# Reordered joins, the last product's weights split ahead, and an add by VectorE into PSUM under TensorE's accumulation

**Profiler page.** One profiled execution on the slowest core, in us unless ns is written; L12 is line 12 of the kernel. 1 busy time (PEld: TensorE's weight loads), 2 busy tenths in 40 slices (PEclk: granted clock), 3 DMA queues, 4 the chain that ended last, 5 costly groups with the idle time before them and its releaser, 6 DMA issues.

```text
span 740.0 us, 9850 instructions
## 1 busy us (share of the span) xinstructions
PE 714.3 (97%) x3744; PEld 609.5 (82%) x3744; DVE 581.2 (79%) x729; ACT 432.1 (58%) x570; POOL 70.9 (10%) x93
## 2 busy tenths in 40 slices
PE   6999999999999999999999999999999999999993
PEld 5778878888888898888898888888887888888872
DVE  3499978888798888987897977898887974466667
ACT  4754466656766657666756666665677433243551
POOL 0000000110020110011110011020000000001000
PEclk9999999999999999999999999999999999999997
DMA  8954525666747756657566666656744326467956
GB/s 295 389 154 111 161 73 159 167 172 180 175 114 171 194 149 174 172 153 171 168 143 174 177 151 163 179 122 188 181 151 143 113 70 191 138 192 210 316 192 256
DMA packets 39120, 128.59 MB, mean 174 GB/s; under 512 B 4385, under 2 KB 5409, under 8 KB 38433
## 3 DMA queue, kind: packets, MB, share of 16 engines
q1 hardware_dynamic: 32016, 102.78, 42.0%
q0 software_dynamic: 6912, 25.17, 19.5%
q10 hardware_dynamic: 144, 0.01, 0.0%
HBM read 123.74 MB, written 4.19 MB: 173 GB/s over the span
## 4 chain that ended last, share of the span: by engine, by line
PE 77%; DVE 11%; ACT 5%; issue 3%; DMA 2%; SPq 1%; POOL 1%; DVEq 0%; POOLq 0%; ACTq 0%
PE ps L1733 33%; PE ps L1735 17%; PE ps L1672 8%; PE ps L1673 8%; PE ps L1671 8%; DMA x_rows<-x 2%; DVE raw_lo L1038 2%; DVE mix L1075 1%; PE ps L1763 1%; PE ps L1761 1%; ACT w_hi L618 1%; DVE a_ops L1107 1%; DVE a_ops L1105 1%; DVE mix L1577 1%; DVE a_ops L1290 1%
## 5 line engine op out<-in xcount | busy, mean ns | idle before, releaser
L1733 PE MATMUL ps<-a_ops,w_hi 128*128 128x512 f32 x1120 | 394.4, 396 | 2.5 <-ACT p_neg L716 1.6
L1735 PE MATMUL ps<-a_ops,raw_lo 128*128 128x256 f32 x1120 | 314.0, 280 | 0.0
L1733 PEld LDWEIGHTS ps<-a_ops,w_hi 128*128 128x128 f32 x1120 | 210.0, 187 | 51.3 <-issue 2.4
L1038 DVE TENSOR_TENSOR raw_lo<-raw,w_hi 128x1024 fp32r<-128x1024 f32 x155 | 188.0, 1219 | 33.8 <-ACT w_hi L618 32.5
L1735 PEld LDWEIGHTS ps<-a_ops,raw_lo 128*128 128x128 f32 x1120 | 211.7, 189 | 0.4
L618 ACT ACTIVATE w_hi<-raw 128x1024 fp32r<-128x1024 f32 x155 | 163.4, 1055 | 65.1 <-PE ps L1735 61.4
L1671 PE MATMUL ps<-w_hi,a_ops 128*128 128x512 f32 x176 | 68.8, 391 | 0.8 <-DVE raw_lo L1451 0.8
L1673 PE MATMUL ps<-w_hi,a_ops 128*128 128x512 f32 x176 | 68.7, 390 | 0.0
L1626 POOL DMA_DIRECT2D raw<-w_heads x40 | 34.9, 872 | 306.3 <-DMA raw<-w_heads 298.8
L1451 DVE TENSOR_TENSOR raw_lo<-raw,w_hi 128x1024 fp32r<-128x1024 f32 x27 | 33.1, 1224 | 32.3 <-ACT w_hi L952 32.3
L1672 PE MATMUL ps<-raw_lo,a_ops 128*128 128x512 f32 x136 | 53.0, 389 | 0.0
(11 more groups left out here) (197 smaller groups left out, 996.2 us busy)
## 6 DMA issues: line engine op xcount, KB each, us to landing
raw<-w_heads SPq DMA_DIRECT2D x100, 512.0 KB, 4.7
raw<-w_heads POOLq DMA_DIRECT2D x40, 512.0 KB, 6.9
raw<-w_out SPq DMA_DIRECT2D x35, 512.0 KB, 4.8
raw<-w_v SPq DMA_DIRECT2D x15, 512.0 KB, 10.1
mix<-xT SPq DMA_DIRECT2D x16, 256.0 KB, 10.0
x_rows<-x SPq DMA_DIRECT2D x4, 1024.0 KB, 14.3
raw_more<-w_out SPq DMA_DIRECT2D x6, 512.0 KB, 5.9
out<-mix SPq DMA_DIRECT2D x6, 512.0 KB, 2.7
```

The lines of the kernel that those rows point to most:

```text
L1038: dve.tensor_tensor(raw_slot(raw_lo, slot), raw_slot(raw, slot), hi_slot(g).bitcast(F32), ALU.subtract).then_inc(w_split, 1)
L1733: pe.matmul(dst, hi[:, w], a_ops[:, a:a + SEQ], start=k == 0 and p in (0, 1, 5), stop=False, skip_group_check=True)
L1735: mm = pe.matmul(dst[:, HALF:SEQ], lo[:, w], a_ops[:, a:a + HALF], start=False, stop=k == KH - 1, skip_group_check=True)
```

**Timings so far.**

| | before |
|---|---|
| time of the profiled execution | 741.75 us |
| its span | 740.0 us |
| TensorE busy | 714.3 us (97%) |
| VectorE busy | 581.2 us (79%) |
| ScalarE busy | 432.1 us (58%) |
| one split of 1024 columns, VectorE (L1451) | 1224 ns |
| one split of 1024 columns, ScalarE (L952) | 1057 ns |
| TensorE busy in 725 to 741 us | 2.40 us |
| VectorE busy in 725 to 741 us | 11.14 us |

**Task.**

```python
hn = _rmsnorm(h, pre_norm_gain[layer])
proj = jnp.einsum('bsd,de->bse', hn, w_in[layer])
q, k, v, g_a, u_b, g_b = jnp.split(proj, split_at, axis=-1)
y_a = _stick_breaking(heads(q), heads(k), heads(v))
y_a = y_a.transpose(0, 2, 1, 3).reshape(b, s, D_SB) * jax.nn.silu(g_a)
y_b = _multiscale_pool(u_b, w_pool[layer], pool_scale[layer]) * jax.nn.silu(g_b)
mix = jnp.concatenate([y_a, y_b], axis=-1)
out = jnp.einsum('bse,ed->bsd', mix, w_out[layer])
h = h + _rmsnorm(out, post_norm_gain[layer])
```

**Patch.** Ten pieces of order and place:

- `LATE` has two steps of product 4 ahead of product 3's first step. The join of p0 with p2 is put ahead of a split, and then VectorE adds p0+p2 onto p1 in its PSUM bank (`join_h`); TensorE's product 3 accumulates onto that sum. `join_g` and `join_c12` are gone: ScalarE copies the sum out with its sign turned, and rows 0 and 1 of the last quarter take their squares and their gain (with -1) straight from PSUM.
- The four steps of the last product have their own high slots (in an operand that is free by then) and are split in turn with the four steps before them; then TensorE does all of row 0's part of p5 before row 1's.
- The gain of four tiles and the means of rows 2 and 3 come behind the last split.
- The residuals of rows 0 and 1 are loaded early into a place of their own.
- Value step 5 is split ahead of the wait for the first norm.
- At the end of the values a sum for product 3 stands before a split, product 2's weights are split earlier, and the copies of the values out of PSUM are spread wider over unit 0.
- At the end of the units two `mix` tiles and one half of the output weights are split earlier.

```diff
-LATE += [(3, 0)] + [(4, q) for q in range(PAIRS)] + [(3, q) for q in range(1, PAIRS)]
+LATE += [(4, 0), (4, 1), (3, 0), (4, 2), (4, 3)] + [(3, q) for q in range(1, PAIRS)]
 LATE += [(5, q) for q in range(PAIRS)]
+LAST = LATE_OF[5, 0]
+SPLIT_ORDER = list(range(LAST - PAIRS)) + [t for q in range(PAIRS) for t in (LAST - PAIRS + q, LAST + q)]
+SPLIT_AT = {t: n for n, t in enumerate(SPLIT_ORDER)}
...
+        def late_hi(t):
+            if t < LAST:
+                return hi_slot(t)
+            a = OP_AT[1] * OPERAND + (t - LAST) * QUARTER
+            return a_ops[:, a:a + QUARTER]
...
+                if t == LATE_STEPS - 1:
+                    sp.wait_ge(late_done, LATE_OF[2, PAIRS - 1] + 1)
+                    for s in TAIL_ROWS:
+                        sp.dma_start(tail_rows(s, 0, D), x[s]).then_inc(tail_loaded[s], 16)
...
             square_of(3)
+            x_hi_of(5)
+            w_hi_of(5)
             for i in range(2, V_STEPS):
...
                         if i == V_STEPS - 1:
                             v_drain(0, 0)
                             v_drain(0, 1)
+                            w_hi_of(V_STEPS + 2)
...
-                    if u == 0 and p < 3:
-                        for s in ((2, 3), (0, 1), (2, 3))[p]:
-                            v_drain(int(p > 0), s)
+                    if u == 0 and p in (1, 3, 4):
+                        for s in {1: (2, 3), 3: (0, 1), 4: (2, 3)}[p]:
+                            v_drain(int(p > 1), s)
...
             copy_out(LAST_UNIT, 6)
-            gate_sigmoid(h, 0)
             mix_hi_of(10)
             mix_hi_of(11)
+            gate_sigmoid(h, 0)
...
-            for t in range(LATE_STEPS - 2):
+            for t in range(LAST - 2):
                 late_hi_of(t + 2)
+                if t + 2 >= LAST - PAIRS:
+                    late_hi_of(t + 2 + PAIRS)
...
             h = HEADS - 1
+            o_lo_of(1)
             combine(LAST_UNIT, 6)
             gate_logsig_of(h, 0)
-            o_lo_of(1)
...
-            def join_g(i):
-
-                dve.wait_ge(kept, 2 + i + 1)
-                g = rows_tile_of(2 + i, 3)
-                dve.tensor_tensor(g, g, rows_tile_of(i, 3), ALU.subtract).then_inc(joined, 1)
+            def join_h(i):
+
+                dve.wait_ge(late_done, LATE_OF[1, PAIRS - 1] + 1)
+                dve.wait_ge(joined, i + 1)
+                dve.tensor_tensor(form_bank(1, i), form_bank(1, i), rows_tile_of(i, 3),
+                                  ALU.add).then_inc(joined, 1)
...
-            def join_c12(i):
-                dve.wait_ge(late_done, LATE_OF[3, PAIRS - 1] + 1)
-                e = rows_tile_of(i, 3)
-                dve.scalar_tensor_tensor(e, e, -1.0, form_bank(3, i), ALU.mult,
-                                         ALU.subtract).then_inc(joined, 1)
...
                     if p == 3:
                         pe.wait_ge(s_split, 3 * PAIRS)
                         pe.wait_ge(kept, 4)
+                        pe.wait_ge(joined, 4)
...
-            for t in range(FORM, LATE_STEPS - 2):
+            for t in range(FORM, LAST):
                 form_step(t)
-            t = LATE_STEPS - 2
-            pe.wait_ge(late_split, t + 1)
-            form_tile(t, 0)
-            pe.wait_ge(late_split, t + 2)
-            form_tile(t + 1, 0).then_inc(c11_done, 1)
-            form_tile(t, 1)
-            form_tile(t + 1, 1).then_inc(c11_done, 1)
+            pe.wait_ge(kept, 2)
+            for i in range(2):
+                for t in range(LAST, LATE_STEPS):
+                    if i == 0:
+                        pe.wait_ge(late_split, SPLIT_AT[t] + 1)
+                    mm = form_tile(t, i)
+                mm.then_inc(c11_done, 1)
```

More of the change, by code:

```diff
@@ L125, in slot_turns @@
         lands(("half", j), half_slot(j))
-    for t in range(LATE_STEPS + 2 * TT):
+    for t in range(LATE_STEPS + 4):
         lands(("late", t), late_slot(t))
@@ L175, in hybrid_layer @@
         not_first = sb("not_first", [P, 1])
+        neg_not_first = sb("neg_not_first", [P, 1])
         with ExitStack() as values:
@@ L348, in hybrid_layer @@
         c11_done = sem("c11_done")
+        tail_loaded = [sem(f"tail_loaded{s}") for s in TAIL_ROWS]
         POOL_CONSTS = 4
@@ L396, in out_weights_of, with tail_rows @@
             return w_out[KK * dc + q // 2][:, a:a + QUARTER]
+        def tail_rows(s, a, b):
+            return x_rows[:, s * D + a:s * D + b]
         def late_base(t):
@@ L577, in _ @@
             load_late(RAW_SLOTS + 2)
-            for t in range(LATE_SLOTS, LATE_STEPS + 2 * TT):
+            for t in range(LATE_SLOTS, LATE_STEPS + 4):
                 sp.wait_ge(late_done, t - LATE_SLOTS + 1)
                 load_late(t)
+                if t == LATE_STEPS - 1:
+                    sp.wait_ge(late_done, LATE_OF[2, PAIRS - 1] + 1)
+                    for s in TAIL_ROWS:
+                        sp.dma_start(tail_rows(s, 0, D), x[s]).then_inc(tail_loaded[s], 16)
             stored = 0
@@ L685, in _ @@
                             act.activation(rstd_part(to, q), turned_part(q), ACT.Copy).then_inc(rstd_spread, 1)
-                if i + 3 < V_STEPS:
+                if 2 < i < V_STEPS - 3:
                     x_hi_of(i + 3)
-                if i > 2:
+                if i > 3:
                     w_hi_of(i + 2)
@@ L825, in _ @@
                         copy_out(u - 1, 6)
-                    if step_of(u, p) + 2 < STEPS:
+                    if 0 < step_of(u, p) - V_STEPS < STEPS - V_STEPS - 2:
                         w_hi_of(step_of(u, p) + 2)
-                    if u == 0 and p < 3:
-                        for s in ((2, 3), (0, 1), (2, 3))[p]:
-                            v_drain(int(p > 0), s)
+                    if u == 0 and p in (1, 3, 4):
+                        for s in {1: (2, 3), 3: (0, 1), 4: (2, 3)}[p]:
+                            v_drain(int(p > 1), s)
                     if r == 0:
@@ L949, in late_hi_of @@
                         act.wait_ge(s_split, 3 * PAIRS)
-                else:
-                    act.wait_ge(late_done, t - HI_SLOTS + 1)
-                act.activation(hi_slot(t), late_raw(t), ACT.Copy).then_inc(late_hi_done, 1)
+                elif t < LAST:
+                    act.wait_ge(late_done, t - HI_SLOTS + 1)
+                else:
+                    act.wait_ge(late_done, LATE_OF[1, PAIRS - 1] + 1)
+                act.activation(late_hi(t), late_raw(t), ACT.Copy).then_inc(late_hi_done, 1)
             def rows_square(s, dc):
@@ L964, in rows_square @@
                     src = form_bank(5, s)
+                elif (s, dc) in ((0, 3), (1, 3)):
+                    act.wait_ge(late_done, LATE_OF[3, PAIRS - 1] + 1)
+                    src = form_bank(3, s)
                 else:
@@ L979, in keep_of @@
             def keep_of(p, i):
-                act.wait_ge(late_done, LATE_OF[p, PAIRS - 1] + 1)
+                if p == 0:
+                    act.wait_ge(late_done, LATE_OF[p, PAIRS - 1] + 1)
+                else:
+                    act.wait_ge(joined, 2 + i + 1)
                 act.wait_ge(s3_split, PAIRS)
@@ L1008, in _ @@
                     keep_of(0, 1)
-                if t == LATE_OF[1, PAIRS - 1] + 1:
+                if t == LATE_OF[6, PAIRS - 1] + 1:
                     keep_of(1, 0)
@@ L1024, in _ @@
             dve.memset(not_first[0:1, :], 0.0).then_inc(vec_const, 1)
-            VEC = 4
+            dve.memset(neg_not_first[:, :], -1.0).then_inc(vec_const, 1)
+            dve.wait_ge(vec_const, 5)
+            dve.memset(neg_not_first[0:1, :], 0.0).then_inc(vec_const, 1)
+            VEC = 6
             def x_lo_of(i):
@@ L1133, in _ @@
                               ALU.add).then_inc(ms_ready, 1)
+            x_lo_of(5)
             dve.wait_ge(rstd_ready, 1)
@@ L1140, in _ @@
                     dve.tensor_copy(rstd_part(to, q), turned_part(q)).then_inc(rstd_spread, 1)
-            for i in range(2, V_STEPS):
+            w_lo_of(5)
+            for i in range(3, V_STEPS):
                 if i + 3 < V_STEPS:
@@ L1145, in _ @@
                     w_sum(0, 2)
-                if i > 2:
+                    a_sum4(3)
+                if i > 3:
                     w_lo_of(i + 2)
@@ L1157, in _ @@
                     if part == 2:
-                        a_sum4(q)
+                        if i < V_STEPS - 1:
+                            a_sum4(q)
+                        else:
+                            w_sum(0, 6)
                         a_lo_of(q, S4)
@@ L1311, in _ @@
                         combine(u - 1, 6)
-                    if p == 0:
+                    if p == 0 and u > 0:
                         w_sum(u, 6)
@@ L1315, in _ @@
                         w_sum(u + 1, 2)
-                    if u == 0 and p < 3:
-                        a_lo_of(3, (S3, A12, A22)[p])
+                    if u == 0 and p in (1, 2):
+                        a_lo_of(3, (S3, A12)[p - 1])
+                    if u == 0 and p == 2:
+                        a_lo_of(3, A22)
```

(57 more changed lines are left out.)

**Outcome.** The edit saved 1.7% of the run time.

The kernel after takes 727.89 us (median of 4 runs, 727.62 to 728.03) against 740.83 us (740.14 to 741.37) before: a ratio of 0.9825, 95% interval 0.9808 to 0.9842, or 12.9 us less. Its profiled execution has a span of 726.3 us, 13.7 us shorter than the one of before.

A forecast was written before the change was run, and what follows sets the result against it. TensorE was taken to set the pace up to the last matmul, VectorE the end behind it; 740.5 us less 5 (waits) and less 4.9 (end) gave about 730.5 us, range 727.5 to 734.

The forecast's parts named there:

- The waits ahead of the end: TensorE's waits at value step 5 (2.4 us), p1's copy (1.6), `mix` tiles (0.7), late splits (0.8) go: 5 us counted.
- The end: Behind TensorE's last matmul: row 1's first update starts near 729.2 instead of 734.05 us, 4.9 us less.
- Fewer joins in VectorE's queue: Behind product 3: two splits and two joins fewer let VectorE finish row 0 when row 1's square is ready.
- No wait for the add into PSUM: Before product 3: the add onto p1 and its copy have two TensorE steps, over 5 us, so no wait.
- The way to slower: Last steps before p5: splits and joins overload VectorE, TensorE waits some 2 us each, about 744 us; slower: chance 0.02.

**Why the prediction was right, and where it was off.**

**The outcome.** 730.5 us was forecast, with 727.5 to 734, and 727.89 us came: 12.9 us less than before instead of some 10, and only 0.4 us above the lower end of the range. The main cause is TensorE's waits up to the start of the output product. With its new 4-byte constant put last in SBUF, so that no other tensor moves, the whole change took 728.34 us; with the changes of the output product alone the kernel took 735.89 us, against 741.05 us before. So 7.5 us come from waits at three places up to there (value step 5, unit 0, the way from the last unit into the output product; by the traces 7.1 us) and 5.2 us from the output product and the end. Where the tensors lie in SBUF makes 0.45 us between two medians, less than the spread of the runs.

**The waits ahead of the end: mechanism right, size too small.** This is the step that was off. The prediction took four rows of TensorE's view of waits (value step 5, the copy of p1 in unit 0, the `mix` tiles, two late splits), 5.5 us in all, and counted 5. By the starts of the same matmuls, before and in the whole change with no other tensor moved, step 5 gave 2.6 us, unit 0 2.2 us, the end of the units with the start of the output product 2.2 us and the late splits (of the last product's weights) 1.4 us: 8.4 us. There are two reasons. Two more rows of the same view lie at the same places and were left out: 0.5 us for the join of p1 at the end of the units and 0.2 us for p0's copy in unit 0, which makes 6.2 us. And the view counts a wait only from a matmul's modelled end. The timeline of TensorE of before at the end of the units (start us, duration us) shows a wait that it does not list at all:

```profile
548.38 0.39 PE L1673 MATMUL ps<-mixed_hi,wp_lo 128*128 128x512 f32 x1
548.91 0.47 PE L1733 MATMUL ps<-a_ops,w_hi 128*128 128x512 f32 x1
549.22 0.28 PE L1735 MATMUL ps<-a_ops,raw_lo 128*128 128x256 f32 x1
```

Where nothing waits, matmuls of this shape start 0.23 us apart, though each is 0.39 us long. Here it is 0.53 us to the next start and 0.31 us to the one behind it, so some 0.4 us are lost with no idle time to speak of. At step 5 it is alike: starts at 35.90 and 38.64, 0.39 us of the first counted as busy, 2.35 us as idle, and 2.5 us lost; the next start behind the wait is 0.31 us later, another 0.08 us. So on average each of the seven listed waits costs some 0.25 us more than its row says, and the eighth has no row: 6.2 us became 8.4 us.

**The end: right, with 4.7 us for 4.9 us forecast.** The prediction let the last row go straight from its square to its updates, since VectorE would be through with the row before it. In after the last row's first update starts 1.86 us behind the start of its square, where before it was 6.62 us. With the last product put back into its old order, the whole change took 729.15 us instead of 727.87 us, because VectorE then stood still 1.36 us for row 0's square. So row 0's early end is worth 1.1 us by the trace and 1.3 us by the times, about a quarter of the gain. In that run the last row's first update still starts 3.0 us behind its square, 3.6 us less than before, because VectorE begins the updates of rows 2 and 3 earlier: in both runs with the change 9.2 us ahead of the last matmul's start (708.74 and 717.99 in after), before 4.3 us (722.74 and 727.01). The timeline of VectorE of before shows what stood just ahead of them, two splits of the last product's weights and two joins:

```profile
719.27 1.22 DVE L1451 TENSOR_TENSOR raw_lo<-raw,w_hi 128x1024 fp32r<-128x1024 f32 x1
720.40 1.27 DVE L1511 SCALAR_TENSOR_TENSOR mix<-mix,ps 128x512 f32<-128x512 f32 x2
721.60 1.22 DVE L1451 TENSOR_TENSOR raw_lo<-raw,w_hi 128x1024 fp32r<-128x1024 f32 x1
722.74 1.28 DVE L1577 SCALAR_TENSOR_TENSOR mix<-mix,out_rstd,raw 128x1024 f32<-128x1024 f32 x1
```

Of the 3.6 us the joins are little, as the next point shows. The early splits and the other moves of that stage were not tried one by one, so how they share the rest stays open.

**Fewer joins in VectorE's queue: right in direction, small.** The prediction had two splits and two joins fewer behind product 3 and gave them no price of their own. With the old joins and without the add into PSUM, the whole change took 728.18 us instead of 727.87 us, within the spread, and the trace gives 0.3 us: the two joins, 1.28 us together, go mostly into time in which VectorE waits anyway for row 2's norm.

**No wait for the add into PSUM: right.** VectorE's adds onto p1 and ScalarE's copies of the sum, and the start of product 3, in after:

```profile
685.30 1.29 DVE L1544 TENSOR_TENSOR ps<-ps,mix 128x512 f32<-128x512 f32 x2
```

```profile
686.71 1.07 ACT L1018 ACTIVATE mix<-ps 128x512 f32<-128x512 f32 x2
```

```profile
690.92 0.39 PE L1715 MATMUL ps<-w_hi,a_ops 128*128 128x512 f32 x1
```

The adds begin 5.6 us and the copies end (at 687.8) 3.1 us ahead of product 3. Onto PSUM two adds take 1.29 us, as much as the two joins before them that write to SBUF (1.29 us). That TensorE can go on there is what the Trainium skill's page "PSUM — Partial Sum Buffer", section "The four PSUM rules", states: writes of VectorE leave the bits alone that decide between adding and overwriting, so a matmul that does not begin a group adds to what VectorE wrote where a matmul had written before. Here p1's matmuls had written the same bank. The traces show its time only.

**The way to slower, some 744 us if VectorE could not keep up with two splits per step and TensorE waited for it: fell.** With two splits per step VectorE still shows idle time of 0.36 us a step, as here in after, and TensorE there has no wait for a late split.

```profile
695.00 1.23 DVE L1496 TENSOR_TENSOR raw_last_lo<-raw_last,w_hi 128x1024 fp32r<-128x1024 f32 x1 [0.36 <-ACT w_hi L978]
```

**Not in the prediction: the place of the tensors in SBUF.** One new 4-byte constant moved all tensors behind it. All five traces of kernels with one more constant there have value steps 6 to 15 at 0.2267 us per matmul, all three without it at 0.2333 us, at the same granted clock of 1.00 in the windows looked at; over 240 matmuls that is 1.6 us. The same five take 139.92 us from the start of the output product to product 4's last step, the three others 140.57 to 140.61 us. In time it came to nothing: the constant alone, added to the kernel before, left it at 741.03 us against 741.05 us. In the profiled run of that kernel 1.6 us went back into a stretch of lower granted clock behind the wait for step 5; in after part of it went into a new wait at the start of unit 0, and in both the units took 0.6 to 0.7 us more. Why the units are slower with it was not settled.

**What to carry to other kernels.**

- Where one engine is busy 97% of the time, add up all its waits, the short ones too, and take each from the starts of the two instructions around it, less the usual distance: here seven waits listed with 6.2 us, and one not listed, were worth 8.4 us.
- Behind the last matmul, what counts is how many rows another engine still has to finish. Ending one row early by reordering the last product cost TensorE nothing here (its last matmul starts at 717.99 us with it and at 718.01 us without) and was worth 1.3 us; taking operations out of the queue of that engine is worth only what does not fall into its own waits.
- A new small tensor can move all the others. When a change adds one, put it last once and compare, before the difference is explained by the change.
